# Output projections closed straight from PSUM, the first feed-forward weights loaded ahead of the modulation weights, and some modulation transfers sent to idle buffers

## What was changed

- **Closings.** For the output projections, ScalarE squares and sums each half of y in its PSUM bank, and VectorE then writes gate times y from the bank to ACC. "post" is left with the root, the reciprocal and the add to X. (The two tiles of layer 1 that are projected early are copied first and multiplied later.) Token tiles 0 to 2 are modulated in their PSUM bank, and the cut reads that bank; a small memset on VectorE marks it free.
- **Order.** The first 256 tokens of feed-forward tile 0 are made in two parts, with the transposes of token tile 3 between them. The transfer of feed-forward tile 2's weights is issued ahead of the modulation's. The weight splits of the second half of the output projection are put at other steps, and the gates' transfers too.
- **Transfers.** Four modulation transfers (both halves of one of layer 0's second group, and one in the first feed-forward product of each layer) go to parts of HH and HL or of GG that are idle then, with waits of their own, and not to the raw slots.

```diff
@@ -30,6 +30,7 @@
 EPS = 1e-6
+AWAY = {(0, 4, 1, 0): "h_first", (0, 4, 1, 1): "h_second", (0, 5, 0, 1): "gates", (1, 5, 0, 1): "gates"}
...
@@ -159,11 +162,15 @@
         ld = tiles(0, 0)
+        steps[-1]["only"] = (0,)
+        later = dict(steps[-1], only=(1,), split=[])
         T_(ph, TT - 2)
+        steps.append(later)
         T_(ph, TT - 1)
+        ahead_ld = load("acols", src=("w1", layer), col=2 * P)
         mod(*fill.pop(0))
         tiles(0, 1, ld)
-        tiles(2)
+        tiles(2, None, ahead_ld)
...
@@ -273,10 +282,10 @@
     step("ybh", tile=2)
+    gate_in(0, 2, 0)
+    gate_in(0, 2, 1)
     step("ybl", tile=2)
     mod(*fill[3])
-    gate_out(0, 2, 0)
-    gate_out(0, 2, 1)
...
@@ -285,9 +294,6 @@
                 mod(0, 4, t // 2)
-            if nb == 0 and t == 1:
-                gate_in(0, 2, 0)
-                gate_in(0, 2, 1)
...
@@ -395,15 +401,17 @@
         for t in range(2 - 2 * nb, TT):
+            if nb == 0 and t == 2:
+                gate_in(1, 2, 0)
+                gate_in(1, 2, 1)
             wout(nb, t, j)
-            if nb == 0 and t in (2, 3):
-                gate_in(1, 2, t - 2)
             if nb:
                 normed(3, t)
     ffn(1, [(1, 5, 0), (1, 5, 1)], [])
     mod_step = {ld: i for i, s in enumerate(steps) if s["kind"] == "mod" for ld in (s["ld"], s["ld"] + 1)}
     mod_step.update({s["vec"][1] + s["vec"][2] // 2: i for i, s in enumerate(steps) if s.get("vec")})
+    ring = [i for i, ld in enumerate(loads) if not ld.get("away")]
...
@@ -418,13 +426,19 @@
     first_gates = next(i for i, s in enumerate(steps) if s["kind"] == "A" and s["what"] == "gate")
+    second_gates = [i for i, s in enumerate(steps) if s["kind"] == "A" and s["what"] == "gate"][1]
+    fourth_out = [i for i, s in enumerate(steps) if s["kind"] == "B" and s["what"] == "wout"][3]
     last_inputs = [i for i, s in enumerate(steps) if s["kind"] == "rg"][-1]
     for i, j in pending:
         rank = [b for w, b in pending if w == i].index(j)
         place = last_inputs if i == first_gates else behind.get(i, i) if rank > 1 else i
         if i == last_qkv and rank > 1:
             place = last_values
-        at = max([at, place] + [mod_step[ld] for ld in range(max(0, owner[j] - 9), owner[j] - 1) if ld in mod_step])
+        if i == second_gates:
+            place = fourth_out
+        if steps[i]["kind"] == "B" and steps[i]["what"] == "wout" and steps[i]["nb"] and rank < 2:
+            place = next(k for k in range(i, len(steps)) if steps[k]["kind"] == ("pre", "cut")[rank] and steps[k]["t"] == TT - 1 - rank)
+        at = max([at, place] + [mod_step[ld] for ld in ring[max(0, ring.index(owner[j]) - 9):max(0, ring.index(owner[j]) - 1)] if ld in mod_step])
...
@@ -576,6 +592,9 @@
                  7: GGF[:, 2048:4096]}
+        PLACES = dict(h_first=EARLY_H[:, 0:2048], h_second=EARLY_H[:, HALF_H:HALF_H + 2048], gates=GGF[:, 2048:4096],
+                      y_first=ACC[:, 1:3, :].rearrange("p t n -> p (t n)"), y_second=ACC[:, 3:5, :].rearrange("p t n -> p (t n)"))
+        EARLY.update({i: PLACES[ld["away"]] for i, ld in enumerate(LOADS) if ld.get("away")})
...
@@ -668,7 +692,7 @@
-            return XCB[:, 0:D] if ph == 0 else GG[:, 2 if ph % 2 else 0, :]
+            return XCB[:, 0:D] if ph == 0 or ph % 2 else GG[:, 0, :]
...
@@ -790,6 +814,16 @@
+        def in_bank(s):
+
+            return s["t"] < 3
+
+        def first_rows_of(s):
+
+            if in_bank(s):
+                return m_bank(s["tm"]).rearrange("p (k n) -> p k n", k=4)
+            return HF[:, 0:4, :]
+
...
@@ -805,6 +839,17 @@
                 if i in EARLY:
+                    place = ld.get("away")
+                    if place in ("h_first", "h_second"):
+                        upto(sp, a_ready, LAST_GATES)
+                    elif place in ("y_first", "y_second"):
+                        upto(sp, m_ready, LAST_TURNS[2 if place == "y_first" else 4])
+                    elif place == "gates" and ld["c"] == 4:
+                        sp.wait_ge(x_new, 2 * TT)
+                    elif place == "gates" and ld["layer"] == 0:
+                        upto(sp, b_ready, FIRST_OUT)
+                    elif place == "gates":
+                        upto(sp, pt_mm, pv_steps(LAST) - 1)
...
@@ -904,6 +949,10 @@
                     ph, t = s["ph"], s["t"]
+                    if ph % 2:
+                        nc.scalar.activation(STAT[:, t, 1:2], STAT[:, t, 0:1], ACT.Sqrt, scale=1.0 / D, bias=YSQ[:, t, 1:2])\
+                            .then_inc(ysum, 1)
+                        continue
...
@@ -944,8 +993,11 @@
                     cols = slice(t * P, t * P + P)
-                    upto(act, m_free, u - 1)
-                    nc.scalar.copy(HH[:, 0:4, cols], HF[:, 0:4, :]).then_inc(h_hi, 1)
+                    if in_bank(s):
+                        act.wait_ge(h_mod, 3 * (ph - 1) + t + 1)
+                    else:
+                        upto(act, m_free, u - 1)
+                    nc.scalar.copy(HH[:, 0:4, cols], first_rows_of(s)).then_inc(h_hi, 1)
...
@@ -1033,9 +1085,15 @@
                         link(nc.scalar.activation(U[:, s["t"], :], V[:, s["t"], :], ACT.Square, accum_out=SV[:, s["t"], 0:1]))
-                    elif s["what"] == "wout" and s["nb"]:
+                    elif s["what"] == "wout":
+                        t, nb = s["t"], s["nb"]
                         act.wait_ge(b_ready[b % 2], b // 2 + 1)
-                        nc.scalar.copy(ACC[:, s["t"], 512:1024], bank).then_inc(b_free[b % 2], 1)
+                        dst = STAT[:, t, 0:1] if nb else YSQ[:, t, 0:1]
+                        scratch = PART[:, :] if s["ph"] == 3 and nb == 0 else junk(1)[:, 0:512]
+                        nc.scalar.activation(scratch, bank, ACT.Square, accum_out=dst).then_inc(y_squared, 1)
+                        act.wait_ge(y_squared, TT * (s["ph"] - 1) + TT * nb + t + 1)
+                        if nb == 0:
+                            link(nc.scalar.activation(YSQ[:, t, 1:2], YSQ[:, t, 0:1], ACT.Identity, scale=1.0 / D, bias=EPSC[:, :]))
...
@@ -1290,17 +1348,22 @@
                         dve.wait_ge(a_lo, 16 * ph)
-                    if nchain > 1:
-                        dve.wait_ge(x_new, nchain - 1)
-                    if t == 0:
-                        for half in (0, 1):
-                            dve.wait_ge(gg_in[half], 32 * ph)
-                    gain = GG[:, (0 if ph in (1, 3) else 2) + (t > 0), :]
-                    V_.tensor_tensor(YG, ACC[:, t, :], gain, ALU.mult).then_inc(yg_ready, 1)
+                    y = ACC[:, t, :]
+                    if ph % 2 == 0:
+                        if nchain > 1:
+                            dve.wait_ge(x_new, nchain - 1)
+                        if t == 0:
+                            for half in (0, 1):
+                                dve.wait_ge(gg_in[half], 32 * ph)
+                        V_.tensor_tensor(YG, y, GG[:, 2 + (t > 0), :], ALU.mult).then_inc(yg_ready, 1)
+                        y = YG
                     dve.wait_ge(ysum, nchain)
                     link(V_.reciprocal(STAT[:, t, 2:3], STAT[:, t, 1:2]))
-                    dve.wait_ge(yg_ready, nchain)
-                    V_.scalar_tensor_tensor(X[:, t, :], YG, STAT[:, t, 2:3], X[:, t, :], ALU.mult, ALU.add).then_inc(x_new, 1)
+                    if ph % 2 == 0:
+                        dve.wait_ge(yg_ready, TT * (ph // 2 - 1) + t + 1)
+                    elif ph == 3 and t < 2:
+                        dve.wait_ge(y_late, t + 1)
+                    V_.scalar_tensor_tensor(X[:, t, :], y, STAT[:, t, 2:3], X[:, t, :], ALU.mult, ALU.add).then_inc(x_new, 1)
...
@@ -1329,13 +1392,21 @@
                     for f in range(4):
-                        ins = V_.tensor_scalar(HF[:, f, :], m_bank(u0)[:, P * f:P * f + P], MODC[:, layer, off + 1, f, v:v + 1],
+                        src = m_bank(u0)[:, P * f:P * f + P]
+                        ins = V_.tensor_scalar(src if in_bank(s) else HF[:, f, :], src, MODC[:, layer, off + 1, f, v:v + 1],
                                                MODC[:, layer, off, f, v:v + 1], ALU.mult, ALU.add)
-                    ins.then_inc(m_free[u0 % 2], 1)
+                    if in_bank(s):
+                        ins.then_inc(h_mod, 1)
+                    else:
+                        ins.then_inc(m_free[u0 % 2], 1)
                 elif k == "cut":
                     cols = slice(s["t"] * P, s["t"] * P + P)
                     dve.wait_ge(h_hi, 2 * s["n"] + 1)
-                    V_.tensor_tensor(HL[:, 0:4, cols], HF[:, 0:4, :], HH[:, 0:4, cols].bitcast(f32), ALU.subtract).then_inc(h_lo[0], 1)
+                    rows = first_rows_of(s)
+                    V_.tensor_tensor(HL[:, 0:4, cols], rows, HH[:, 0:4, cols].bitcast(f32), ALU.subtract).then_inc(h_lo[0], 1)
+                    if in_bank(s):
+                        dve.wait_ge(h_lo[0], s["n"] + 1)
+                        V_.memset(MARK[:, :], 0.0).then_inc(m_free[s["tm"] % 2], 1)
```

(35 more changed lines are left out.)

## The computation

```python
for layer in range(DEPTH):
    mod_p = ada_params(c_ctx[None, :], w_mod[layer], b_mod[layer])   # silu(c) @ w_mod + b_mod, six parts
    mod_s = ada_params(c, w_mod[layer], b_mod[layer])
    hp = modulate(rmsnorm(xp, norm_mix_pre[layer]), mod_p[0], mod_p[1])
    hs = modulate(rmsnorm(xs, norm_mix_pre[layer]), mod_s[0], mod_s[1])
    ...                      # even: gMLP and RG-LRU, odd: attention; then the output projection, y = mixed @ w_out
    xp = xp + mod_p[2] * rmsnorm(yp, norm_mix_post[layer])
    xs = xs + mod_s[2] * rmsnorm(ys, norm_mix_post[layer])
    hp = modulate(rmsnorm(xp, norm_ffn_pre[layer]), mod_p[3], mod_p[4])
    hs = modulate(rmsnorm(xs, norm_ffn_pre[layer]), mod_s[3], mod_s[4])
    xp = xp + mod_p[5] * rmsnorm(sq_relu_mlp(hp, w_ffn_in[layer], w_ffn_out[layer]), norm_ffn_post[layer])
    xs = xs + mod_s[5] * rmsnorm(sq_relu_mlp(hs, w_ffn_in[layer], w_ffn_out[layer]), norm_ffn_post[layer])
```

## The kernel as it stood

| | before |
|---|---|
| median of 3 runs | 1478.32 us (1475.91 to 1479.49) |
| profiled execution: its time, its span | 1474.63 us, 1472.8 us |
| TensorE (PE) busy | 1411.0 us, 96% of the span |
| weight loads (PEld) busy | 1208.0 us, 82% |
| VectorE (DVE) busy | 701.2 us, 48% |
| ScalarE (ACT) busy | 538.2 us, 37% |
| GpSimd (POOL) busy | 572.2 us, 39% |
| chain that ended last | PE 78%, DVE 6%, POOL 3%, ACT 3%, DMA 2% |
| DMA over the span | 153.76 MB, mean 104 GB/s |

### One profiled run, no edit

How to read it: one execution, slowest core, us unless ns; L and a number is a source line. 1 busy time by engine, 2 the same in 40 slices (tenths; PEclk the granted TensorE clock), 3 DMA queues, 4 the chain that set the end, 5 groups by cost and what they waited for, 6 DMA issues and landing times.

```text
span 1472.8 us, 19791 instructions
## 1 busy us (share of the span) xinstructions
PE 1411.0 (96%) x7958; PEld 1208.0 (82%) x7958; DVE 701.2 (48%) x1227; ACT 538.2 (37%) x900; POOL 572.2 (39%) x443
## 2 busy tenths in 40 slices
PE   5999999899999999999899999998999999999998
PEld 3876776699898898898677867787989989989986
DVE  4477854632435435435763578626322222222235
ACT  4376804622131131231451367537312312322222
POOL 1431404434253243343242568542542442442440
PEclk9999999999999999999999999999999999999999
DMA  9524254236333333343334200042343212212201
GB/s 348 155 89 143 87 172 143 75 118 137 101 115 114 115 115 115 101 129 114 129 127 152 85 1 1 2 136 65 115 129 100 86 58 86 87 58 86 87 29 72
DMA packets 95026, 153.76 MB, mean 104 GB/s; under 512 B 10764, under 2 KB 49368, under 8 KB 94936
## 3 DMA queue, kind: packets, MB, share of 16 engines
q1 hardware_dynamic: 82432, 145.76, 30.2%
q10 hardware_dynamic: 12504, 6.75, 1.8%
HBM read 149.58 MB, written 2.92 MB: 104 GB/s over the span
## 4 chain that ended last, share of the span: by engine, by line
PE 78%; DVE 6%; POOL 3%; ACT 3%; issue 2%; DMA 2%; DVEq 0%; ACTq 0%; POOLq 0%
PE PS L1568 23%; PE PS L1570 23%; PE PS L1569 23%; POOL WL L1152 2%; PE PS L1619 2%; PE PS L1866 1%; PE PS L1855 1%; DMA RAW<-in_w_ffn_in 1%; DVE X L1303 1%; PE PS L1834 1%; PE PS L1717 1%; PE PS L1835 1%; ACT WH L865 1%; DVE HL L1338 1%; DVE XCB L1299 1%
## 5 line engine op out<-in xcount | busy, mean ns | idle before, releaser
L1152 POOL TENSOR_TENSOR WL<-RAW,WH 128x512 fp32r<-128x512 f32 x340 | 465.6, 1403 | 713.5 <-ACT WH L865 696.1
L1568 PE MATMUL PS<-HH,WH 128*128 128x384 f32 (+1 forms) x1152 | 357.6, 310 | 7.8 <-DVE HL L1338 3.3
L1569 PE MATMUL PS<-HL,WH 128*128 128x384 f32 (+1 forms) x1152 | 355.7, 309 | 0.0
L1570 PE MATMUL PS<-HH,WL 128*128 128x384 f32 (+1 forms) x1152 | 355.7, 309 | 0.0
L865 ACT CAST WH<-RAW 128x1024 fp32r<-128x1024 f32 x170 | 169.2, 1047 | 446.2 <-PE PS L1570 330.9
L1568 PE MATMUL PS<-WH,AH 128*128 128x512 f32 x640 | 250.3, 391 | 0.4 <-DVE AL L1355 0.4
L1570 PE MATMUL PS<-WH,AL 128*128 128x512 f32 x640 | 249.5, 390 | 0.0
L1569 PE MATMUL PS<-WL,AH 128*128 128x512 f32 x640 | 249.3, 390 | 0.0
L1568 PEld LDWEIGHTS PS<-HH,WH 128*128 128x128 f32 x1152 | 218.6, 190 | 17.5 <-issue 10.7
L1569 PEld LDWEIGHTS PS<-HL,WH 128*128 128x128 f32 x1152 | 218.6, 190 | 0.6
L1570 PEld LDWEIGHTS PS<-HH,WL 128*128 128x128 f32 x1152 | 218.4, 190 | 0.0
(11 more groups left out here) (222 smaller groups left out, 1641.1 us busy)
## 6 DMA issues: line engine op xcount, KB each, us to landing
RAW<-in_w_mod SPq DMA_DIRECT2D x43, 1024.0 KB, 5.1
RAW<-in_w_ffn_in SPq DMA_DIRECT2D x32, 1024.0 KB, 5.5
RAW<-in_w_ffn_out SPq DMA_DIRECT2D x32, 1024.0 KB, 4.7
RAW<-in_w_in_even SPq DMA_DIRECT2D x7, 1024.0 KB, 5.2
RAW<-in_w_qkv SPq DMA_DIRECT2D x6, 1024.0 KB, 5.0
RAW<-in_w_out_even SPq DMA_DIRECT2D x4, 1024.0 KB, 4.9
GG<-gates ACTq DMA_DIRECT2D x16, 256.0 KB, 3.8
RAW<-in_w_out_odd SPq DMA_DIRECT2D x4, 1024.0 KB, 4.9
```

The source lines that it names most:

```text
L1152: ins = nc.gpsimd.tensor_tensor(cut(ring_view(WL, ld, j)), cut(w_view(ld, b)), cut(ring_view(WH, ld, j)).bitcast(f32), ALU.subtract)
L1568: MM(out, wh, xh, start=first, stop=False)
L1569: MM(out, wh, xl, start=False, stop=False)
L1570: return MM(out, wl, xh, start=False, stop=last)
```

## A guess before measuring

TensorE, busy 96% of the span, was taken as the bound, so only its idle time and slow stretches could be won: 3.5 + 5 + 5, about 13 us, giving 1465 us, range 1458 to 1475.

## Timing with the edit

| | before | after |
|---|---|---|
| median | 1477.99 us (1475.91 to 1479.49, 4 runs) | 1491.51 us (1490.47 to 1494.93, 4 runs) |
| profiled execution, span | 1472.8 us | 1493.1 us |
| TensorE busy | 1411.0 us, 96% | 1410.2 us, 94% |
| VectorE busy | 701.2 us | 687.4 us |
| granted clock, mean | 0.989 | 0.979 |

A forecast was written before the change was run, and what follows sets the result against it.

The forecast's parts named there:

- the weights behind the modulation come earlier: Layer 0's closing, 262 to 292 us: one of the gains counted into the 5 us won of 9; no size of its own.
- 3.5, 5 and 5 us: Gains forecast for the second half of layer 0's output projection, layer 0's closing and layer 1's closing.
- the rest of the kernel keeps its order: Everything outside the three stretches: claimed to keep its order, with no time added or taken.
- the splits of feed-forward weights move behind the closings' steps: Part of the strongest way to a slower time, at the closings: some 8 us exposed per layer; slower had 0.06.
- The 1486: Time in us forecast for the slower way, with one transfer and split of some 8 us exposed per layer.
- The wait for weights in layer 0's output projection: Second half of that projection, 222 to 235 us: transfers into idle buffers start earlier, 3 to 4 us won, clock included.
- The closings: Layer 0 from 262 to 292 us: 5 us won of 9; layer 1's closing, of the same shape: 5 us.
- VectorE paces the closing: Layer 0's closing, 262 to 276 us: VectorE busy 13.17 of 14 us sets the pace, PE idle 3.5 us.

## Afterwards

### Why the prediction was wrong

The forecast was 1465 us, a gain of about 13 us, with 0.06 for slower. The measured time is 1491.51 us, 13.5 us slower than before.

**The main cause of the slowdown** is the place of two weight splits in the engines' ordered lists. With the early transfer of feed-forward tile 2's weights and one modulation half in GG, the guard that keeps a weight split behind the modulation products its transfer has to wait for (the last line that sets `at`) no longer saw the modulation, since it counts only raw transfers and leaves out the nearest. The scheduler put the splits of tiles 4 and 5 ahead of the cut of the last token tile, in both layers. ScalarE then waited 10.27 us for a transfer (started at 273.48 us, when a raw slot came free) with a ready activation behind it, GpSimd made the weights' remainders ahead of the token tile's (5.38 us), and TensorE waited 15.0 us in one layer and 15.3 in the other. With only those splits put behind the last cut, the same kernel took 1464.20 us, 27.3 us less. The two long waits shrank from 30.3 to 4.1 us, which is 26.2 of the 30.5 us between the two profiled spans (1493.1 and 1462.6).

**The clock makes most of the rest.** After the long wait TensorE ran at a granted clock of 0.50 from 288 to 292 us, that is at the lower of its two levels, 1.2 GHz; with the splits put back it ran at 1.00 from 275 to 280. From the first product behind the wait to the 25th it took 6.95 us, against 4.27 us with the splits put back: 2.7 of the remaining 4.3 us. In layer 1 the same stretch took 6.59 against 5.82 us, only 0.8 us more, since there the kernel with the splits put back started slowly too, behind a wait of 2.04 us. Its window (length, busy PE, PEld, DVE, ACT, POOL, clock, DMA share, GB/s):

```profile
1013.00:1017.00 4.00, 3.32 (x11) 3.35 (x12) 0.02 (x1) 0.00 (x0) 0.54 (x1) 0.59 0.96 276
```

The Trainium skill, "TensorE: Matmul & The Clock Gate", section "What's actually happening", says that an idle TensorE drops to 1.2 GHz and comes back to 2.4 GHz after sustained work; the trace agrees, with 0.50 in the row behind the wait and 0.87 in the next 8 us.

**The step that failed** was the one that put the new order of the weight splits at nothing. The prediction took "the weights behind the modulation come earlier" as a gain, added 3.5, 5 and 5 us, and said that "the rest of the kernel keeps its order". It did not ask at which step the readers of the early transfer, and those of the transfer after it, would now stand, and they moved ahead of the last cut. The diff showed it: the guard goes over raw transfers alone and leaves out the nearest. In place of nothing, the move cost 27.3 us. The danger was named, "the splits of feed-forward weights move behind the closings' steps", and priced at one transfer and split of some 8 us per layer, 1486 us in all. The exposed transfer and split were the right mechanism, but the price was too low. The chain shows 6.90 us for the transfer, 1.05 for the first cast and 5.38 for the four remainders, 13.3 us and not 8, and then 1.23 us for the token tile's own remainder; the slow clock comes on top. The 1486 does not add up either: twice 8 us on the forecast of 1465 is 1481 us, on the 1478 of before 1494. And slower was given 0.06, far too little.

**The terms of the gain** can be read from the kernel with the splits put back. The whole of it was 12.5 us faster than before, where 13 us were forecast, but the parts were not those of the sum. TensorE's timelines show one product at four places, first in before, then in that kernel:

```profile
239.93 0.39 PE L1568 MATMUL PS<-WH,ACCR 128*128 128x512 f32 x1
234.84 0.39 PE L1652 MATMUL PS<-WH,ACCR 128*128 128x512 f32 x1
...
292.01 0.35 PE L1568 MATMUL PS<-HH,WH 128*128 128x256 f32 x1 [1.28 <-ACT XCB L992]
283.24 0.28 PE L1652 MATMUL PS<-HH,WH 128*128 128x256 f32 x1
...
999.09 0.39 PE L1568 MATMUL PS<-WH,HH 128*128 128x512 f32 x1
990.28 0.39 PE L1652 MATMUL PS<-WH,HH 128*128 128x512 f32 x1
...
1033.83 0.36 PE L1568 MATMUL PS<-HH,WH 128*128 128x256 f32 x1 [1.40 <-ACT XCB L992]
1023.65 0.28 PE L1652 MATMUL PS<-HH,WH 128*128 128x256 f32 x1
```

The lead is 5.1 us behind the stretch in which layer 0's output projection waited for weights, 8.8 us behind layer 0's closing, the same 8.8 us ahead of layer 1's, and 10.2 us behind it, which is the difference of the profiled spans (1472.8 and 1462.6). These shares come from one execution of each kernel.

- **The wait for weights in layer 0's output projection** was taken as 3 to 4 us won. From 217 to 240 us TensorE is busy 23.00 us at clock 1.00, against 20.08 us at 0.93 before, and the kernel goes from 0.15 us behind (223.20 against 223.05) to 5.1 us ahead: 5.2 us, more than forecast. With the closings alone the wait was still there (1.86 us), so the gain comes from the modulation transfers in idle buffers or the new places of the splits, and not from the closings. These two were not run apart.
- **The closings** were taken as 5 us won in each layer. With all that the change does there, layer 0's gave 3.7 us and layer 1's 1.4 us (3.7 and 2.9 in the kernel whose weights of feed-forward tiles 2 and 3 are transferred behind the modulation's again). With the closings alone the time was 1474.65 us, a ratio of 0.9993 (0.9979 to 1.0008). That VectorE paces the closing was read from its 13.17 busy us of 14; its load fell, yet its step per token tile went only from 6.33 to 5.79 us, and 0.82 us of that step is now a wait for ScalarE. What the split of tile 0's first part gives by itself was not run.

So two of the three terms were too high and one too low, and that the kernel without the misplaced splits came near 1465 us is in part luck.

### What to carry to other kernels

Where engines take their work from one ordered list, a transfer is only as harmless as what stands behind its reader: with the same transfer at the same time, moving the reader behind one cut was worth 27.3 us. When a change reorders transfers or takes some out of a shared ring, list for each engine which instruction now waits for which transfer, and what ready work stands behind it, before counting the transfer as won. A rule that derives places from "the preceding n transfers" should be read again whenever the list it counts over changes.

### What was not expected of the hardware

Nothing new of the hardware decided this case. One thing is of use: a wait can cost TensorE more than itself. Behind the wait of 15.0 us, from 288.26 to 294.16 us, it started 18 products of 384 columns, one in about 0.32 us, and from 294.16 on one in about 0.175 us, so the slow start cost about 18 x 0.145 = 2.6 us more. The length of the wait alone does not decide it. With the splits put back, a wait of 2.04 us in layer 0 was followed by full speed (products 0.175 us apart from 275.24 us on), and one of the same 2.04 us in layer 1 by ten products 0.32 us apart, from 1013.68 to 1017.00 us.
